# Reordering the opening and the side work of the front stage of a streaming-encoder block

### Which function is being tuned?

```python
mod = c @ w_ada[l] + b_ada[l]
shift, scale, gate = jnp.split(mod, 3, axis=-1)
h = rmsnorm(x, g_norm[l]) * (1.0 + scale[:, None, :]) + shift[:, None, :]
proj = h @ w_in[l]
q, k, v, f_logit, z_a, u, z_b, g_a, g_b = jnp.split(proj, offsets, axis=-1)
log_f = jax.nn.log_sigmoid((f_logit + b_f[l]).astype(jnp.float32))
y_a = forgetting_attention(q.reshape(hs), k.reshape(hs), v.reshape(hs), log_f)  # logits += F[t]-F[s], F = cumsum(log_f)
y_a = y_a.reshape(Bsz, S, FOX_WIDTH) * jax.nn.silu(z_a)
y_b = s5_ssm(u, a_re[l], a_im[l], log_dt[l], b_re[l], b_im[l], c_re[l], c_im[l], d_skip[l])
y_b = jax.nn.gelu(y_b)
y_b = y_b * jax.nn.sigmoid(y_b @ w_glu[l] + b_glu[l]) * jax.nn.silu(z_b)
merged = jax.nn.sigmoid(g_a) * (y_a @ w_up_a[l]) + jax.nn.sigmoid(g_b) * (y_b @ w_up_b[l])
x = x + gate[:, None, :] * (merged @ w_out[l])
return rmsnorm(x, g_final)
```

### What was edited?

* VectorE computes the S5 coefficients up to `ki` before it takes the modulation column, and ALR before `root(1)`; ScalarE makes all four copies of the modulation row. The third turn of block 0 goes to the bank `pma`. dt is loaded ahead of x. The transposes of C (c) move from units 2-5 to units 10-13, and the other side work some five units later.
* From block 1 on the copies go "A, A, D" in place of "A, D". In the last block V comes ahead of u. The gate bias unit G follows the first four units.
* Pool asks for x of blocks 2 to 15 as soon as it has normalised a tile; SyncE did it before.
* U_d is laid out so that a store writes 4 KB per row; stage 2 reads each U tile with two transfers instead of one.
* The transpose of G waits only for the copy of the one before (`s_g1`), and comes 10 (last one 8) units after V's last unit, instead of 7.

```diff
@@ -91,7 +91,7 @@
     K.Q_d = dscr("Q_d", [8, KR, T // 2], BF16)
     K.V_d = dscr("V_d", [8, 128, 64, 65], BF16)
     K.yaT_d = dscr("yaT_d", [NCH, 128, 4, 512], BF16)
-    K.U_d = dscr("U_d", [2, 32, 16, 8, 512], BF16)
+    K.U_d = dscr("U_d", [2, 2, 32, 16, 8, 256], BF16)
     K.M_d = dscr("M_d", [32, 128, 10, 128], BF16)
     K.tab_d = dscr("tab_d", [32, 128, 2, 512], BF16)
     K.y_d = dscr("y_d", [8, 512, 512], BF16)
@@ -134,10 +134,10 @@
     W = Ctx()
     W.blocks = []
     for s in range(NS):
-        units = [("u", s, i) for i in range(4)]
+        units = [(kind, s, i) for kind in ("Vu" if s == NS - 1 else "uV") for i in range(4)]
         if 1 <= s <= 4:
-            units.append(("G", s, s - 1))
-        units += [(kind, s, i) for kind in ("V", "K") + (("Q",) if s % 2 else ()) for i in range(4)]
+            units.insert(4, ("G", s, s - 1))
+        units += [(kind, s, i) for kind in ("K",) + (("Q",) if s % 2 else ()) for i in range(4)]
         W.blocks.append(units)
     W.uses = [key for units in W.blocks for key in units]
     W.at = {key: i for i, key in enumerate(W.uses)}
@@ -150,7 +150,7 @@
         elif key[1] == 0:
             W.by[key] = "A"
         else:
-            W.by[key] = "AD"[turn % 2]
+            W.by[key] = "AAD"[turn % 3]
             turn += 1
         a += W.by[key] == "A"
         d += W.by[key] == "D"
@@ -160,23 +160,22 @@
     W.pe, W.act, W.dve, W.sp = [[[] for _ in range(n)] for _ in range(4)]
 
     def first(s):
-        return W.at[("u", s, 0)]
-
-
-    W.turn = [(6, 7, 9, 10), (8, 10, 12, 14)] + [(3, 5, 7, 9)] * (NS - 2)
+        return W.at[W.blocks[s][0]]
+
+
+    squares = [None, first(0), first(1) + 3, first(2), first(3) + 1, first(3) + 13] + [first(s - 2) + 8 for s in range(6, NS)]
+    turns = [None, (7, 9, 10, 11), (11, 12, 14, 15), (8, 9, 10, 11), (9, 11, 12, 14)] + [(4, 6, 7, 9)] * (NS - 5)
     for s in range(1, NS):
-        at = first(0) if s == 1 else first(1) if s == 2 else first(1) + 13 if s == 3 else first(s - 2) + 8
         for i in range(4):
-            W.act[at + i].append(("sq", s, i))
+            W.act[squares[s] + i].append(("sq", s, i))
         if s >= 2:
-            W.dve[at + 3 + (s == 2)].append(("root", s))
-        t = W.turn[s - 1]
+            W.dve[squares[s] + 4].append(("root", s))
         for k in range(4):
-            W.pe[first(s - 1) + t[k]].append(("turn", s, k))
-            (W.dve if k % 2 else W.act)[first(s - 1) + t[k] + 1].append(("turned", s, k))
-
+            t = first(s - 1) + turns[s][k]
+            W.pe[t].append(("turn", s, k))
+            (W.dve if k % 2 else W.act)[t + 1].append(("turned", s, k))
     for g in range(32):
-        t = 10 + (9 * g) // 2
+        t = 15 + (9 * g) // 2
         W.dve[t].append(("P", g))
         W.dve[t + 1].append(("Q", g))
         W.pe[t + 4].append(("m", g))
@@ -184,35 +183,33 @@
         W.dve[t + 5].append(("m", g))
         W.sp[t + 6].append(("m", g))
     for b in range(16):
-        t = 153 + (21 * b) // 5
+        t = 161 + 4 * b
         W.dve[t].append(("t", b))
         W.act[t + 2].append(("t", b))
         W.sp[t + 3].append(("t", b))
     for sl in range(4):
-        W.pe[sl + 2].append(("c", sl))
-        W.dve[sl + 3].append(("c", sl))
+        W.pe[sl + 10].append(("c", sl))
+        W.dve[sl + 11].append(("c", sl))
     for q in range(4):
         t = W.at[("G", q + 1, q)]
         if q < 3:
             W.sp[t + 1].append(("wa", q + 1))
-        t = first(6) + 5 * q
-        W.sp[t - 4].append(("wi", q))
+        t = first(5) + 12 * q
+        W.sp[t - 10].append(("wi", q))
         W.dve[t].append(("wo", q))
         W.sp[t + 1].append(("wo", q))
     for ch in range(NCH):
         t = W.at[("V", 2 * ch + 1, 3)]
         W.act[t + 1].append(("f", ch))
+        late = 8 if ch == NCH - 1 else 10
         W.pe[t + 4].append(("f", ch))
         W.dve[t + 5].append(("f", ch))
-        W.pe[t + 7].append(("g", ch))
-        W.dve[t + 8].append(("g", ch))
-        W.sp[min(t + 9, n - 1)].append(("g", ch))
+        W.pe[t + late].append(("g", ch))
+        W.dve[t + late + 1].append(("g", ch))
+        W.sp[t + late + 2].append(("g", ch))
     for half in range(2):
         for fc in range(4):
             W.sp[W.at[("u", 8 * half + 7, fc)] + 1].append(("u", half, fc))
-    for s in range(2, NS):
-
-        W.sp[6 if s == 2 else first(1) + 7 if s == 3 else first(s - 2) + 2].append(("x", s))
     return W
 
 
...
@@ -391,18 +389,9 @@
             engine.wait_ge(s_pfd, W.nd[at[key]])
 
         def sp_prog():
-            def x_in(s):
-                for t in XT:
-                    if s >= 1:
-                        sp.wait_ge(s_hnp if t < 2 else s_hnd, 2 * (s - 1) + t % 2 + 1)
-                    r0 = s * 512 + t * 128
-                    sp.dma_start(out=xt[:, t], in_=K.x[r0:r0 + 128, :]).then_inc(s_x[t], 16)
-
             def event(key):
                 kind = key[0]
-                if kind == "x":
-                    x_in(key[1])
-                elif kind == "m":
+                if kind == "m":
                     g = key[1]
                     sp.wait_ge(s_ma, g + 1)
                     sp.wait_ge(s_md, g + 1)
@@ -440,7 +429,7 @@
                     _, half, fc = key
                     both_evicted(sp, ("u", 8 * half + 7, fc))
                     for d in range(2):
-                        sp.dma_start(out=K.U_d[d, 8 * fc:8 * fc + 8, :, :, half * 256:(half + 1) * 256].rearrange("g c i n -> (g c) i n"),
+                        sp.dma_start(out=K.U_d[half, d, 8 * fc:8 * fc + 8].rearrange("g c i n -> (g c) i n"),
                                      in_=uT[:, fc, 8 * d:8 * d + 8, :]).then_inc(s_uh[fc], 16)
 
             sp.dma_start(out=cT_s[:], in_=K.cT).then_inc(s_cT, 16)
...
@@ -477,6 +468,11 @@
                 sp.wait_ge(s_uh[fc], 64)
 
         def pool_prog():
+            def x_in(s, t):
+                r0 = s * 512 + t * 128
+                pool.wait_ge(s_hnp if t < 2 else s_hnd, 2 * (s - 1) + t % 2 + 1)
+                pool.dma_start(out=xt[:, t], in_=K.x[r0:r0 + 128, :]).then_inc(s_xq[t], 16)
+
             def norm(s):
 
                 pool.wait_ge(s_rs, s + 1)
@@ -485,6 +481,9 @@
                 for t in range(2):
                     pool.tensor_scalar(out=hn[s % 2][:, t, :], in0=xt[:, t, :], scalar1=rstd[s % 2][:, t:t + 1], scalar2=None,
                                        op0=ALU.mult).then_inc(s_hnp, 1)
+                    if 1 <= s and s + 1 < NS:
+                        for t2 in (XT[:2] if t == 0 else XT[2:]):
+                            x_in(s + 1, t2)
 
             def weight(dst, c0, w, sem):
                 pool.dma_start(out=dst[:], in_=K.w_in[:, c0:c0 + w].rearrange("(kc p) n -> p kc n", p=128)).then_inc(sem, 16)
@@ -507,11 +506,11 @@
                     pool.wait_ge(s_hTa, 2 * (s + 1))
                     pool.wait_ge(s_hTd, 2 * (s + 1))
                     pool.dma_start(out=K.hT_d[s // 2], in_=h_t[:]).then_inc(s_hst, 16)
-                if s == 1:
-                    norm(2)
+                if 1 <= s <= 3:
+                    norm(s + 1)
                 both_evicted(pool, ("V", s, 3))
                 pool.dma_start(out=K.V_d[:, :, s * 4:s * 4 + 4, :].rearrange("h p t e -> p h t e"), in_=Vs[s % 2][:]).then_inc(s_vst[s % 2], 16)
-                if 1 <= s and s + 2 < NS:
+                if s >= 4 and s + 2 < NS:
                     norm(s + 2)
                 both_evicted(pool, ("K", s, 3))
                 for half in range(2):
@@ -523,12 +522,18 @@
                     for half in range(2):
                         pool.dma_start(out=K.Q_d.rearrange("(f a) r n -> a r f n", a=2)[half, 0:64, :, b * 512:(b + 1) * 512],
                                        in_=Qs[half * 64:half * 64 + 64]).then_inc(s_qst, 16)
+                if s == 3:
+                    norm(5)
             for i in range(2):
                 pool.wait_ge(s_kst[i], 32 * 8)
                 pool.wait_ge(s_vst[i], 16 * 8)
             pool.wait_ge(s_qst, 32 * 8)
             pool.wait_ge(s_hst, 16 * 8)
 
+
+        def turn_bank(s, k):
+            return pma[:].bitcast(BF16).rearrange("p (i n) -> p i n", i=2) if (s, k) == (0, 2) else ptr[k % 2][:]
+
         def pe_prog():
             def turn(s, k):
 
@@ -536,14 +541,14 @@
                 if k == 0:
                     pe.wait_ge(s_hnp, 2 * (s + 1))
                     pe.wait_ge(s_hnd, 2 * (s + 1))
-                if n >= 2:
+                if n >= 3:
                     if n % 2 == 0:
                         pe.wait_ge(s_hTa, n // 2)
                     else:
                         pe.wait_ge(s_hTd, n // 2)
                 for i in range(2):
                     for t in range(4):
-                        mm = pe.transpose(out=ptr[n % 2][:, i, t * 128:(t + 1) * 128], in_=hn[s % 2][:, t, (2 * k + i) * 128:(2 * k + i + 1) * 128],
```

(63 more changed lines are left out.)

### Where does the old version spend its time?

How to read it: one execution, slowest core, us unless ns; L and a number is a source line. 1 busy time by engine, 2 the same in 40 slices (tenths; PEclk the granted TensorE clock), 3 DMA queues, 4 the chain that set the end, 5 groups by cost and what they waited for, 6 DMA issues and landing times.

```text
span 2275.9 us, 50489 instructions; the slowest of 8 cores (2251.7 to 2275.9 us)
## 1 busy us (share of the span) xinstructions
PE 2012.0 (88%) x17458; PEld 1090.9 (48%) x17458; DVE 1068.0 (47%) x1927; ACT 1503.7 (66%) x1938; POOL 319.6 (14%) x367
## 2 busy tenths in 40 slices
PE   5589976988768888988979999989999999999997
PEld 1354533443335555555545555555555544444443
DVE  4476766677644565655621111221111256655664
ACT  2354443546537899999979999999999933323332
POOL 1132213223110122222120000010000011101100
PEclk9799988989887999999989999999999999999999
DMA  9646567454474778876552222253222233123320
GB/s 258 147 138 196 165 168 225 156 173 132 137 209 140 179 197 191 199 182 188 152 151 76 88 74 77 73 149 110 76 74 85 62 121 112 50 63 111 111 75 37
DMA packets 171795, 301.92 MB, mean 133 GB/s; under 512 B 24232, under 2 KB 106568, under 8 KB 168328
## 3 DMA queue, kind: packets, MB, share of 16 engines
q1 hardware_dynamic: 126752, 169.48, 25.8%
q0 software_dynamic: 43936, 127.06, 20.7%
q10 hardware_dynamic: 864, 2.15, 0.3%
HBM read 227.12 MB, written 85.20 MB: 137 GB/s over the span
## 4 chain that ended last, share of the span: by engine, by line
PE 51%; ACT 7%; DMA 5%; issue 4%; DVE 3%; SPq 0%; POOL 0%; DVEq 0%; ACTq 0%; POOLq 0%
PE a_S L1468 19%; PE a_O L1491 9%; ACT a_pT L1656 5%; PE z_pf L1591 5%; DMA a_V<-V_d 4%; PE a_S L1591 4%; PE z_pf L1577 2%; PE a_O L1591 2%; PE a_S L1577 2%; PE a_S L1562 2%; PE z_pf L1562 2%; PE a_O L1577 1%; PE a_O L1562 1%; DVE z_x L1788 1%; PE z_pf L1521 1%
## 5 line engine op out<-in xcount | busy, mean ns | idle before, releaser
L1656 ACT ACTIVATE a_pT<-a_S 128x1024 bf16<-128x1024 f32 x1056 | 1028.6, 1024 | 85.0 <-PE a_O L1491 26.3
L1468 PE MATMUL a_S<-a_Q,a_K 70*128 70x512 bf16 (+3 forms) x2304 | 650.0, 367 | 98.7 <-ACT a_pT L1656 52.9
L1491 PEld LDWEIGHTS a_O<-a_V,a_pT 128*128 128x128 bf16 x8448 | 399.6, 98 | 219.5 <-issue 14.5
L1491 PE MATMUL a_O<-a_V,a_pT 128*128 128x65 bf16 x8448 | 437.2, 195 | 0.4 <-ACT a_pT L1656 0.4
L1468 PEld LDWEIGHTS a_S<-a_Q,a_K 70*128 70x128 bf16 x2304 | 173.6, 98 | 281.0 <-issue 221.3
L1765 DVE SCALAR_TENSOR_TENSOR z_t<-z_th,z_pf 128x512 f32<-128x512 bf16 x56 | 38.5, 687 | 265.5 <-PE z_pf L1577 261.4
L1429 POOL DMA_DIRECT2D out<-z_x x28 | 15.0, 536 | 956.9 <-DVE z_x L1788 956.0
L657 PE MATMUL p_pf<-p_hT,wu 128*128 128x512 bf16 x512 | 123.4, 399 | 14.2 <-DVE p_K L812 10.4
L486 POOL TENSOR_SCALAR p_hn<-p_x,p_rstd 128x1024 bf16<-128x1024 f32 x32 | 104.6, 3270 | 215.4 <-DVE p_rstd L829 215.4
L631 PE MATMUL p_pf<-wv,p_hT 128*128 128x512 bf16 x512 | 125.3, 389 | 1.3 <-DVE p_uT L812 1.3
L657 PE MATMUL p_pf<-p_hT,wk 128*128 128x512 bf16 x512 | 118.7, 385 | 0.0
(11 more groups left out here) (336 smaller groups left out, 3059.7 us busy)
## 6 DMA issues: line engine op xcount, KB each, us to landing
a_K<-K_d SPq DMA_DIRECT2D x288, 140.0 KB
a_V<-V_d SPq DMA_DIRECT2D x288, 130.0 KB
p_x<-x SPq DMA_DIRECT2D x60, 512.0 KB, 6.5
z_x<-x POOLq DMA_DIRECT2D x32, 512.0 KB, 12.1
out<-z_x POOLq DMA_DIRECT2D x32, 512.0 KB, 3.7
M_d<-s_M SPq DMA_DIRECT2D x32, 320.0 KB, 3.3
z_mg<-M_d POOLq DMA_DIRECT2D x32, 320.0 KB, 4.8
V_d<-p_V POOLq DMA_DIRECT2D x16, 520.0 KB, 6.2
```

The lines of the kernel that those rows point to most:

```text
L1468: mm = pe.matmul(S[a % 2][:, c0:c0 + nq * 128], lhsT=k_t[:, k0:k0 + 128], rhs=q_t[:, i0 * 128:(i0 + nq) * 128], start=(j == 0), stop=(not ...
L1491: mm = pe.matmul(o3[:, i0 + t, :], lhsT=pT[a % 3][:, c0:c0 + 128], rhs=v_t[:, kt - 8 * c, :], start=new, stop=ends)
L1656: act.activation(out=pT[a % 3][:], in_=S[a % 2][:], func=AF.Exp).then_inc(s_exp, 1)
```

### How long did it take before?

| what | before |
|---|---|
| median of the runs | 2286.3 us |
| profiled execution: its time, its span on the slowest core | 2277.9 us, 2275.9 us |
| first matmul of a unit, last unit's matmuls, first matmul of attention | 68.93, 660.34 to 662.2, 678.11 us |
| TensorE busy, 100 to 150 us, clock | 49.78 of 50 us, 0.99 |
| TensorE busy, 300 to 350 us, clock | 37.33 of 50 us, 0.84 |
| TensorE busy, 350 to 400 us, clock | 37.62 of 50 us, 0.86 |
| VectorE, ScalarE busy, 300 to 350 us | 30.73, 14.07 us |
| one copy of a 128x512 unit on VectorE, ScalarE | 0.69, 0.60 us |

### Faster or slower?

The kernel now needs 2.9% less time.

The kernel after takes 0.971 of the time of the kernel before (95% interval 0.966 to 0.977), 66 us less: its runs of 2213.1, 2213.2 and 2225.4 us stand against 2279.9, 2283.1 and 2286.3 us before. In some executions, the profiled one of the kernel after among them, the cores of one die showed a lower granted clock (0.90 for 0.97) and took longer; they are left out of all numbers here, so that readings of after are from cores 4 to 7, and for the front stage also from 2 and 3, whose clock fell only behind it.

A forecast was written before the change was run, and what follows sets the result against it. TensorE's projections run back to back unless held, so its holds and the low granted clock after them pace the front. 14 + 40 + 8 + 3 = 65 us off 2286.3 gives 2221 us, range 2194 to 2256.

The forecast's parts named there:

- The opening: After the first three units: TensorE's 18.55 us hold behind VectorE's S5 chain goes, normalised rows come slightly later; 14 us.
- The middle: Between 100 and 670 us: 40 of TensorE's 81 us of waits come back, plus 8 us from the clock.
- The gate wait: In the middle: TensorE's 34.4 us at the forget-gate transpose behind a late VectorE; gate steps get three more units of slack.
- The clock: In the middle: the granted clock falls less often, giving 8 us.
- The copies: In the middle: a third instead of half on VectorE takes some 35 of 0.69 us, 24 us, off it.
- The end: Before attention, after a 15.88 us hold: V ahead of u lets the gate's last rows leave earlier; 3 us.

### Why was the prediction right, and where its terms were not?

The prediction was 65 us less, 2221 us; measured are 66 us less, 2217 us as the mean of the kernel's runs (0.971 of 2283 us). The sum held; its terms did so only in part, and that they cancel is luck.

**The cause.** The measured gain, 66 us, lies almost wholly in the front stage: attention starts at 615.3 us instead of 671.5 (medians over the cores), 56 us earlier. Two causes are shown by putting parts back into the new kernel. First, the transposes of C no longer hold TensorE in the first units: with them alone put back TensorE stands 16.70 us again behind VectorE's S5 chain, and it takes 11.3 us more from the first unit to attention. Second, VectorE is less late where the w_out products stand beside the S5 matrices: with the products close together and their loads asked for late, half of the copies on VectorE, and the gate transpose three units nearer, all three put back, it takes 18.9 us more, 15.4 of them in that stretch; any of them alone costs 7.6 to 12.8. That these three share one shortage of VectorE is argued from the place and from the sum. With these four parts and the loads of x through SyncE all put back, the kernel is at 0.989 (0.983 to 0.995) of the kernel before, and 18.4 of the 51.5 us between first unit and attention are still gained. Those belong to what was not tried alone (V ahead of u in the last block, the later unit numbers, the gate's matmuls waiting for a copy and no longer for all rows), and how they divide stays open.

**The opening, predicted 14 us: right, 17 measured.** The step was that TensorE's hold of 18.55 us behind VectorE's S5 chain goes and a shorter one for the normalised rows of block 1 comes. It did: 4.12 us instead, and the gate sums of chunk 0 come 17 us earlier, 3.5 of them because the units start earlier. (The gate sums are two small matmuls that each chunk of two blocks has four units behind V's last unit; they serve here as marks of time.) The prediction named both the earlier chain and the removal of the transposes. The removal was what counted for the hold: with the chain early but the transposes back in the first units, the stretch from the first unit to these sums took 74.9 us, as in the kernel before (75.0). What the earlier chain adds once the transposes are gone was not tried.

**The middle, predicted 40 us of waits and 8 us of clock: too large by some 11.** From the gate sums of chunk 0 to the last unit's end TensorE takes 475.2 us, 36.5 less than the 511.7 before (medians), where 48 were counted. The step that failed is that a wait of 34.4 us for the gate sums, and others beside it, 40 us in all, could be had back by slack and fewer copies. The gate wait did vanish (36.4 us before on core 4, 1.2 after), but waits for copies of Q and for S5 products took its place, and TensorE's waits in this stretch fell by only 25 us, from 79.1 to 54.0. With the slack alone taken back, 32.8 us of gate wait returned and the time grew by 7.6 us: the wait was where VectorE's lateness showed, not what made it. The clock gave more than was counted: the granted clock between the first unit and the last rose from 0.92 to 0.97, and TensorE's busy time for the same instructions fell by 13 us (432.8 to 419.6), for 8 predicted. x asked for by Pool, which was to help too, gave nothing in the sum: through SyncE again the time is 551.7 us from first unit to attention, for 551.9.

**Half of the middle was in one place.** The stretch between the gate sums of chunks 2 and 3 gave 17.8 of the 32.4 us between those of chunks 0 and 6. There VectorE stood 6.75 and 8.87 us for the load of w_out, core 4 of before (start us, us, engine, line, operation, idle before it):

```profile
322.90 2.29 DVE L952 TENSOR_TENSOR s_big<-w,gate_bc 128x2048 bf16<-128x2048 f32 x1 [6.75 <-DMA w<-w_out]
...
341.55 2.29 DVE L952 TENSOR_TENSOR s_big<-w,gate_bc 128x2048 bf16<-128x2048 f32 x1 [8.87 <-DMA w<-w_out]
343.75 0.68 DVE L812 CAST p_K<-p_pf 128x512 bf16<-128x512 f32 x1
...
344.59 1.86 PE L657 MATMUL p_pf<-p_hT,wu 128*128 128x512 bf16 x4 [8.05 <-DVE p_K L812]
```

TensorE's 8.05 us are named after a copy of K, which stood in VectorE's order behind the product that waited for the load. The prediction counted w_out among several small things; the products 5 units apart, with their loads asked for four units ahead, alone cost 10.0 us.

**The copies, predicted 24 us off VectorE: 24.7 of copying went**, 36 copies of 0.69 us, but VectorE's busy time fell by only 19 us (399.9 to 381.2 between first unit and last). Part of the rest went to Pool: with x asked for by SyncE in place of Pool the same instructions of VectorE take 7.7 us less (373.5 us). Put back alone, the copies cost 12.8 us in the profiled execution and 7.9 by the spans of all executions; what they cost lies in the blocks of the w_out products, none of it in the six blocks ahead of them.

**The end, predicted 3 us: 2.4 on core 4**, where the hold fell from 16.34 to 13.91 us. On cores 2 and 6 it is 3.1 and 3.5 us, on cores 3, 5 and 7 nothing or less. The last of the gate's rows still goes out 5.3 us behind the last unit on core 4 (9.1 before). U read in two pieces cost nothing, as said: with its layout put back the second stage takes 1588.4 us, as with it (1588.0).

**What was not foreseen.** The second stage, whose program changed only in how U is read, is 7 us shorter than in the one profiled execution of before (1588.0 and 1594.9 us). It takes 1585 to 1592 us in every kernel with a part put back, so no part that was tried accounts for it, and no cause is shown. These 7 us, which nobody had counted, and the 3 that the opening gave beyond its 14 make up for most of the 11 that the middle lacks. That is luck, and it is why the sum fits better than its terms.

### What carries over to other kernels?

In a program in which each engine keeps one fixed order, as here, a wait names the place where lateness is met, not where it arises: before counting it as gain, look up what stood ahead of the late instruction on the engine that was late, here a load asked for four units ahead of its use. Slack given to one consumer can move the wait to the next (32.8 us of waits, 7.6 us of time); work taken from the late engine shortened the time only in the stretch in which that engine was late. Fixes of the same stretch need not add up (30.4 us singly, 18.9 together), so the worth of a bundle is measured by putting back groups too, not only single parts.

### What did the runs show that was not expected?

* Three units more of slack for the gate transpose took 32.8 us of waits away from one line of TensorE on core 4 and changed the time by 7.6 us and the sum of its waits by 4.6 us.
* Asking for x through SyncE or through Pool makes no difference in the sum (551.7 and 551.9 us). Yet with x through SyncE and the w_out spacing, the gate slack, the copies and the transposes of C put back too, the stretch of the w_out products grew by 24.2 us; it grew by 9.8 with the middle three of these alone and by 6.3 with x alone. VectorE's waits for the load of w_out are then 12.7 us, for 6.2 with the three (medians). Loads of w_out and of x stand in the same queue there, which may be the reason; no run shows it.
* Requests by Pool lengthen instructions of VectorE: with x asked for by Pool VectorE is busy 381.2 us, by SyncE 373.5; with the w_out spacing, the gate slack and the copies put back it is 402.2 us by Pool, and with the transposes of C as well 394.4 by SyncE. One S5 product of a median of 0.44 us took 1.96 us beside Pool's request for x and its normalisation, and 1.09 us beside the normalisation alone.
* Behind a hold of 18.55 us the eight matmuls of a V unit took 3.42 us on core 4 of before, the next such unit of eight 1.89 us:

```profile
97.19 3.42 PE L631 MATMUL p_pf<-wv,p_hT 128*128 128x512 bf16 x8
...
103.10 1.89 PE L631 MATMUL p_pf<-wv,p_hT 128*128 128x512 bf16 x8
```

The granted clock by stretches, core 4 of before (stretch; its length; busy us and instructions of PE, PEld, DVE, ACT, POOL; clock; DMA share; GB/s), was 0.66 of 2.4 GHz around the hold, a mixture of the levels of 1.2 and 2.4 GHz, and then the upper level alone:

```profile
75.00:100.00 25.00, 6.45 (x25) 2.90 (x24) 15.18 (x30) 6.55 (x14) 7.60 (x3) 0.66 0.70 160
100.00:150.00 50.00, 49.39 (x341) 27.90 (x347) 30.36 (x73) 25.59 (x52) 9.90 (x7) 1.00 0.47 139
```

The Trainium skill, "TensorE: Matmul & The Clock Gate", Part 1, has the clock throttled by default and released by activity; these rows agree, with the slow unit right behind the 18.55 us in which TensorE stood.
